# Channel sums of a LayerNorm as pairs of 64-column matmuls in one PSUM bank

**Trace summary.** One profiled execution on the slowest core, in us unless ns is written; L12 is line 12 of the kernel. 1 busy time (PEld: TensorE's weight loads), 2 busy tenths in 40 slices (PEclk: granted clock), 3 DMA queues, 4 the chain that ended last, 5 costly groups with the idle time before them and its releaser, 6 DMA issues.

```text
span 1725.3 us, 39697 instructions; the slowest of 8 cores (1711.1 to 1725.3 us)
## 1 busy us (share of the span) xinstructions
PE 1520.5 (88%) x13518; PEld 897.2 (52%) x13518; DVE 901.1 (52%) x1800; ACT 904.2 (52%) x1856; POOL 583.7 (34%) x812
## 2 busy tenths in 40 slices
PE   4577998989999888999999767999998999999984
PEld 3244755666767455666777454444444444444432
DVE  2256565545545666656564430326365553636466
ACT  2234556566776455676777532435445353545353
POOL 2455454544444555555444440100101110010012
PEclk9799999999999999999999878899999999999997
DMA  9746213242311221121111234744544555454433
GB/s 194 116 73 90 76 58 82 68 99 57 93 38 44 68 75 59 53 75 51 62 55 46 63 89 88 170 132 129 159 139 137 164 155 151 132 169 120 137 101 146
DMA packets 113895, 173.08 MB, mean 100 GB/s; under 512 B 33985, under 2 KB 74961, under 8 KB 113698
## 3 DMA queue, kind: packets, MB, share of 16 engines
q1 hardware_dynamic: 90962, 131.21, 25.4%
q0 software_dynamic: 22736, 39.33, 11.9%
HBM read 132.57 MB, written 60.00 MB: 112 GB/s over the span
## 4 chain that ended last, share of the span: by engine, by line
PE 51%; DVE 14%; DMA 12%; issue 9%; ACT 6%; POOL 4%; SPq 3%; DVEq 1%; another core or an unknown queue 0%; ACTq 0%; POOLq 0%
PE pS L837 5%; PE pA L825 5%; PE pB L825 5%; DMA vo<-T 5%; PE pB L690 4%; PE pO L799 4%; PE pA L690 4%; PE pS L825 4%; PE pM L860 3%; PE pT L860 3%; DMA w<-w_in 3%; PE pS L778 2%; SPq L1462 2%; PE pA L707 2%; PE pB L811 2%
## 5 line engine op out<-in xcount | busy, mean ns | idle before, releaser
L943 ACT ACTIVATE PT<-pS 128x512 bf16<-128x512 f32 (+2 forms) x390 | 213.9, 573 | 87.9 <-PE pS L778 87.3
L690 PE MATMUL pB<-w,xnT 128*128 128x512 bf16 x640 | 156.0, 388 | 10.8 <-DMA w<-w_in 10.5
L799 PE MATMUL pO<-VA,PT 128*128 128x130 bf16 x2176 | 146.2, 222 | 18.1 <-DVE T L1138 15.8
L690 PE MATMUL pA<-w,xnT 128*128 128x512 bf16 x640 | 153.5, 383 | 6.7 <-DMA w<-w_in 6.1
L837 PE MATMUL pS<-U,cw 128*32 128x512 bf16 (+3 forms) x2560 | 128.5, 344 | 23.2 <-DMA U<-u_scr 15.8
L799 PEld LDWEIGHTS pO<-VA,PT 128*128 128x128 bf16 x2176 | 134.2, 99 | 25.4 <-issue 22.7
L778 PE MATMUL pS<-qT,KT 128*128 128x256 bf16 x726 | 132.2, 275 | 11.9 <-ACT PT L943 11.9
L943 ACT ACTIVATE PT<-pM 128x512 bf16<-128x512 f32 (+1 forms) x194 | 111.4, 574 | 57.0 <-PE pM L778 56.7
L1179 DVE SCALAR_TENSOR_TENSOR u<-tb,pB 128x512 bf16<-128x512 f32 (+2 forms) x72 | 45.3, 629 | 131.1 <-PE pB L825 106.4
L825 PE MATMUL pA<-XN,w1a 128*128 128x512 bf16 (+2 forms) x432 | 97.4, 371 | 10.1 <-ACT tb L969 7.1
L837 PEld LDWEIGHTS pS<-U,cw 128*32 128x32 bf16 x2560 | 57.5, 99 | 82.5 <-issue 41.7
(11 more groups left out here) (202 smaller groups left out, 3196.2 us busy)
## 6 DMA issues: line engine op xcount, KB each, us to landing
U<-u_scr SPq DMA_DIRECT2D x224, 135.0 KB, 3.0
x_scr<-xg SPq DMA_DIRECT2D x33, 512.0 KB, 2.6
x1n<-x_scr SPq DMA_DIRECT2D x33, 512.0 KB, 4.6
xg<-x SPq DMA_DIRECT2D x32, 512.0 KB, 4.2
xt<-x_scr POOLq DMA_DIRECT2D x32, 512.0 KB, 6.1
y<-xt SPq DMA_DIRECT2D x32, 512.0 KB, 2.9
ko<-T SPq DMA_DIRECT2D x32, 256.0 KB, 4.4
vo<-T SPq DMA_DIRECT2D x32, 256.0 KB, 4.5
```

Source lines behind the costliest of these rows:

```text
L690: mm = pe.matmul(bank[b][:, :], input_of(piece[1])[:, dt, :], w0[:, j, dt, :], start=dt == 0, stop=dt == 7)
L799: mm = pe.matmul(bank[b][0:w, c * 130 : (c + 1) * 130], PT[:, p, k, o : o + w], values[:, key_slot(n, j), x, :], start=q == 0 and k == 0 a ...
L943: act.activation(out=PT[:, p % NPT, k, 0:e], in_=bank[b][:, 0:e], func=AF.Exp, scale=0.125).then_inc(out[b], 1)
```

**Starting point.**

| what | value |
|---|---|
| three timed runs | 1721.37, 1765.64 and 1844.6 us (median 1765.64) |
| profiled execution, its own time | 1726.84 us |
| its span on the slowest core | 1725.3 us |
| TensorE busy over the span | 1520.5 us (88%) |
| VectorE, ScalarE, GpSimd busy | 52%, 52%, 34% |
| second layer, 1140 to 1680 us (540 us): TensorE busy | 513.97 us |
| the same stretch: VectorE, ScalarE busy | 279.89 us, 257.38 us |
| the same stretch: share of the DMA engines, granted clock | 0.48, 1.00 |

**Reference program.**

```python
def _layernorm(x, g, b):
    xf = x.astype(jnp.float32)
    mu = jnp.mean(xf, axis=-1, keepdims=True)
    var = jnp.mean(jnp.square(xf - mu), axis=-1, keepdims=True)
    y = (xf - mu) * lax.rsqrt(var + LN_EPS) * g.astype(jnp.float32) + b.astype(jnp.float32)
    return y.astype(x.dtype)

def _conv_layer(x, conv_state, norm_g, w_in, w_dw, b_dw, ln_g, ln_b, w_out):
    xn = _rmsnorm(x, norm_g)
    z = jnp.einsum('btd,de->bte', xn, w_in)
    a, b, g = jnp.split(z, [C_WIDTH, 2 * C_WIDTH], axis=-1)
    u = a * jax.nn.sigmoid(b)
    ...
    c = lax.conv_general_dilated(ctx, w_dw.astype(ctx.dtype)[:, None, :], window_strides=(1,),
                                 padding='VALID', dimension_numbers=('NWC', 'WIO', 'NWC'),
                                 feature_group_count=C_WIDTH) + b_dw.astype(ctx.dtype)
    c = jax.nn.silu(_layernorm(c, ln_g, ln_b)) * jax.nn.silu(g)
    y = x + jnp.einsum('btc,cd->btd', c, w_out)
    return y, ctx[:, -(CONV_WIDTH - 1):]
```

**Modification.** The matrix of ones has 64 columns instead of 128. Both sums of a step go into one bank, `pO0`: that of `yb` into partitions 0 to 63, that of `ysq` into partitions 64 to 127, by two matmuls on two column strips. Mean, squared mean and variance are computed on 64 partitions; the mean and the standard deviation are written to both halves of `mr`, which takes a second copy and a second square root. VectorE's subtraction waits for the square and for both copies of the mean; the semaphores change accordingly.

```diff
         elif kind == "ST" and x == 0:
-            use(("ST", n, "m"), "pO0")
-            use(("ST", n, "s"), "pO1")
+            use(("ST", n, "sums"), "pO0")
...
-    onesb = sb1("onesb", [128, 128], BF16)
+    onesb = sb1("onesb", [128, 64], BF16)
...
                 at.wait_ge(*copied("CV", n, x))
-                at.wait_ge(*free("ST", n, "m"))
-                mm = pe.matmul(bank["pO0"][:, 0:Tn], onesb[:, :], yb[:, n % 2, x, 0:Tn], start=x == 0, stop=x == 7)
+                at.wait_ge(*free("ST", n, "sums"))
+                pe.matmul(bank["pO0"][0:64, 0:Tn], onesb[:, :], yb[:, n % 2, x, 0:Tn], start=x == 0, stop=x == 7, tile_position=(0, 0))
+                mm = pe.matmul(bank["pO0"][64:128, 0:Tn], onesb[:, :], ysq[:, x % 2, 0:Tn], start=x == 0, stop=x == 7, tile_position=(0, 64))
                 if x == 7:
                     mm.then_inc(full["pO0"], 1)
-                at.wait_ge(*free("ST", n, "s"))
-                mm = pe.matmul(bank["pO1"][:, 0:Tn], onesb[:, :], ysq[:, x % 2, 0:Tn], start=x == 0, stop=x == 7)
-                if x == 7:
-                    mm.then_inc(full["pO1"], 1)
...
                 at.wait_ge(normed, 8 * n)
-                act.activation(out=mr[:, 0, 0:Tn], in_=bank["pO0"][:, 0:Tn], func=AF.Copy, scale=1.0 / 1024)
-                act.activation(out=mr[:, 2, 0:Tn], in_=bank["pO0"][:, 0:Tn], func=AF.Square, scale=1.0 / 1024).then_inc(out["pO0"], 1)
+                lo, hi = slice(0, 64), slice(64, 128)
+                act.activation(out=mr[hi, 2, 0:Tn], in_=bank["pO0"][lo, 0:Tn], func=AF.Square, scale=1.0 / 1024).then_inc(mean_squared, 1)
+                act.activation(out=mr[lo, 0, 0:Tn], in_=bank["pO0"][lo, 0:Tn], func=AF.Copy, scale=1.0 / 1024)
+                act.activation(out=mr[hi, 0, 0:Tn], in_=bank["pO0"][lo, 0:Tn], func=AF.Copy, scale=1.0 / 1024).then_inc(mean_ready, 1)
                 if n == NG - 1:
 
                     act.activation(out=stt[:, 58:59], in_=stt[:, 56:57], func=AF.Sqrt)
-                at.wait_ge(*copied("ST", n, "s"))
-                act.activation(out=mr[:, 1, 0:Tn], in_=mr[:, 1, 0:Tn], func=AF.Sqrt, bias=stt[:, 56:57]).then_inc(std, 1)
+                at.wait_ge(*copied("ST", n, "sums"))
+                act.activation(out=mr[lo, 1, 0:Tn], in_=mr[hi, 1, 0:Tn], func=AF.Sqrt, bias=stt[hi, 56:57])
+                act.activation(out=mr[hi, 1, 0:Tn], in_=mr[hi, 1, 0:Tn], func=AF.Sqrt, bias=stt[hi, 56:57]).then_inc(std, 1)
...
             elif kind == "P2S":
                 Tn = tokens_of(n)
-                at.wait_ge(full["pO1"], n + 2)
-                at.wait_ge(*copied("ST", n, "m"))
-                R_ = mr[:, 1, 0:Tn]
-                dve.scalar_tensor_tensor(R_, bank["pO1"][:, 0:Tn], 1.0 / 1024, mr[:, 2, 0:Tn], ALU.mult, ALU.subtract).then_inc(out["pO1"], 1)
+                at.wait_ge(mean_squared, n + 1)
+                at.wait_ge(mean_ready, n + 1)
+                hi = slice(64, 128)
+                dve.scalar_tensor_tensor(mr[hi, 1, 0:Tn], bank["pO0"][hi, 0:Tn], 1.0 / 1024, mr[hi, 2, 0:Tn], ALU.mult, ALU.subtract).then_inc(out["pO0"], 1)
...
-                at.wait_ge(*copied("ST", n, "m"))
+                at.wait_ge(mean_ready, n + 1)
                 dve.tensor_tensor(a, yb[:, n % 2, x % 8, cut], mr[:, 0, cut], ALU.subtract).then_inc(centered, 1)
```

More of the change, by code:

```diff
@@ L610, in build_program @@
     uo_ready, uh_ready = sem("uo_ready"), sem("uh_ready")
-    mean2, std, inv_std, centered, normed, silu, c_ready = (sem(n) for n in ("mean2", "std", "inv_std", "centered", "normed", "silu", "c_ready"))
+    mean_squared, mean_ready = sem("mean_squared"), sem("mean_ready")
+    std, inv_std, centered, normed, silu, c_ready = (sem(n) for n in ("std", "inv_std", "centered", "normed", "silu", "c_ready"))
     xt_in = [sem("xt_in%d" % j) for j in range(4)]
```

**Effect.** New time over old: 1.0058, so slower.

The changed kernel is slower by a little: 1735.73 us (median of 6) against 1728.08 us for the kernel before (median of 6), a ratio of 1.0058 with a 95% interval of 1.0039 to 1.0078. The ratio makes it about 10 us.

A forecast was written before the change was run, and what follows sets the result against it. TensorE was taken to set the second stage's pace, busy 513.97 of 540 us. Terms of -14 + 2 + 7 = -5 us, from the low end of the times before, gave 1717 us, range 1704 to 1766 us.

The forecast's parts named there:

- That the pairs overlap: Second stage, sums on TensorE: two matmuls on two strips of 64 columns run side by side, taking 14.1 us from TensorE.
- The rival that foresaw a loss: A pair's matmuls read different tiles and do not overlap; nothing saved, chain grows, about 1731 us; no separate chance given.
- What a pair saves: Sum pieces on TensorE: 0.22 us saved per 512 columns, 14.1 us in all, less 2 us for 0.03 us offsets.
- What ScalarE's work costs at a border: One more operation ahead of VectorE's subtraction and one more root: about 1.1 us per group, 6 of 9 groups, 7 us.
- The sum: Whole kernel: -14 us for overlapped pairs, +2 us for offsets within pairs, +7 us for ScalarE, together -5 us.
- Within 2%: Forecast class for the whole kernel's time against before: neither faster nor slower by over 2%, chance 0.95.
- the range: Whole kernel's time after the change: 1704 to 1766 us, up to the median of before for the same scatter.
- a start at the low end of the times before: Forecast's base: low end of three earlier times, 1721.37 to 1844.6 us, and the profiled 1726.84 us.
- The path: ScalarE's added operations stand in its order ahead of the tanh freeing pA, for which TensorE already waits 5 times.

**Why the prediction was wrong.**

The main cause of the slowdown: at each of the eight group borders ScalarE has one more copy and one more square root ahead of the tanh that frees the bank pA, and TensorE waits for that tanh. Two runs show it from both sides. With only those operations added to the kernel before, the time rose by 14 us (1738.54 and 1739.14 against 1724.57 us). With the change in full, but these two operations on GpSimd, it was 1723.61 us, 0.9994 of before (0.9977 to 1.0012), where the change as it stands has 1.0058 (1.0039 to 1.0078); the two still stood ahead of VectorE's reciprocal there, so what costs is their place in ScalarE's order.

- **That the pairs overlap** was right: their two matmuls start 0.01 us apart. The rival that foresaw a loss because they would not overlap named the wrong mechanism, though its 1731 us came close to the outcome.
- **What a pair saves** was mis-sized. The prediction took half of the 0.44 us less 0.03 us, 12 us in all. Measured is 0.10 us for a piece. It overlooked that the width of TensorE's strips changes once more, from 32 to 64 and then to 128 columns. With the sums on the convolution's strips of 32 the distance from the convolution to them fell from 0.31 to 0.21 us, so a change of width costs 0.10 us. With the width unchanged the weights of the sums are loaded 0.21 us ahead, during the convolution's last matmuls; with a changed width their load, 0.11 us long, comes with the sums. The Trainium skill says in "TensorEngine Tiling (Array Packing)", Key Properties, that a change of the tiling mode, not of the tile alone, drains TensorE; the traces agree in that the load waits for the convolution, with 0.10 us as the cost. Also, the two pieces at each border save nothing in the end, as TensorE waits for ScalarE there. Within the groups six of the nine took 0.5 to 0.6 us less each, two (of 144 and 384 tokens) took the same, and the last took 0.7 us more, which makes 2.6 us.
- **What ScalarE's work costs at a border** was mis-sized, and this turned the sign. The prediction had 1.1 us for each of 6 groups, 7 us; the two spacings that it adds, 0.48 and 0.74 us, make 1.22, which alone would not have changed the sign. The stretch from the last `ysq` to the tanh grew from 5.86 to 7.44 us, by 1.58 us: about 0.60 for the copy, 0.73 for the root, and 0.26 because operations that write half of the partitions follow each other at 0.60 us and not at 0.48. The borders together lost 12.0 us: 1.6 to 1.9 us in each of seven, and 0.3 us in the first, where the group has 144 tokens and the stretch grew by only 0.70 us. With 1.38 us behind the group of 384 tokens the eight stretches grew by 11.6 us together. The end lost another 1.1 us.
- **That TensorE's waits have a price of their own** was missing. After the longest one, 4.27 us, the granted clock was 0.54 and two sets of 8 matmuls took 5.1 us instead of 2.6. Before, the wait there was 2.82 us and they took 4.3 us. Some 3.5 us of the loss are matmuls at the low clock. This term is less steady than the others: with the operations on ScalarE alone it was some 1.2 us more than before, though the whole loss was as large.
- **The sum** was -14 + 2 + 7 = -5 us, and what came by the traces is -2.6 + 12.0 + 1.1 + 0.4 = 10.9 us, 10.8 before rounding. "Within 2%", the forecast's likeliest class, did hold, and so did the range, but both would have held with no effect at all and say nothing for the mechanism; the direction was wrong. Of the distance from 1717 to 1735.73 us the sum makes some 16; the rest comes from a start at the low end of the times before, about 1722 us, where their median of six was 1728.08. The path was named rightly (ScalarE's order, tanh, pA), and it was the two sizes set against each other that were both off the same way.

With the main cause taken away, the pairs gain nothing that can be measured: without the second copy and the second root at all the ratio was 0.9999 (0.9983 to 1.0015). They save 0.5 to 0.6 us within a full group and lose 0.26 us of it at the border.

**What to carry to other kernels.**

An operation on half of the partitions cost ScalarE as much here as on all of them (0.59 us for the copy, 0.72 us for the root), so work that is halved across partitions and then copied is doubled in time; count it where another engine waits behind it, in the order of its queue. Here 0.10 us saved on each of many pieces was outweighed by 1.6 us or more at seven places where the busiest engine stands still. Before narrowing a matmul, look at the widths of its neighbours, and price both changes.

**What the runs showed of the hardware.**

Successive operations of ScalarE overlap by about 0.11 us when both write all 128 partitions (0.59 us long, 0.48 us apart). They did so too where the second wrote only partitions 0 to 63 (0.48 us apart, in the kernel with the added operations alone). They did not where an operation wrote partitions 64 to 127 or followed one that did (0.58 or 0.59 us long, 0.59 to 0.62 us apart), whether it read the same half (that kernel again) or the other one. The Trainium skill has this overlap as about 93 ns, in "ScalarE: Activation LUTs", What ACT_TABLE_LOAD costs; the trace agrees for full operations and not for these, and there the measurement decides. What makes the difference was not isolated.

GpSimd's multiplication by 1.0 from one half of the partitions to the other took 1.5 us for 64x512 fp32, while a multiplication and addition on 128x512 fp32 within the same partitions, in the kernel's first layer, takes 0.64 us (mean of 66). Whether the other half or the work of the other engines at that time makes it slow was not tried.
